# First expert pair of the first expert stage loaded into the idle top of the work buffer, first two experts' loads written outside the loop

### Which function is being tuned?

```python
def ec_moe(h, router_w, router_b, w_gate, w_up, w_down):
    cap = CAPACITY_FACTOR * S // N_EXPERTS          # 32 tokens per expert
    aff = jax.nn.softmax(logits, axis=-1)
    gate, idx = lax.top_k(jnp.swapaxes(aff, 1, 2), cap)
    xg = h[bidx, idx]
    hid = jax.nn.silu(jnp.einsum("becd,edf->becf", xg, w_gate)) * jnp.einsum("becd,edf->becf", xg, w_up)
    y = jnp.einsum("becf,efd->becd", hid, w_down) * gate[..., None]
    return jnp.zeros_like(h).at[bidx, idx].add(y)

def first_block(...):
    for l in range(DEPTH):                           # DEPTH = 2
        ...                                          # adaln, mixer (Fourier and convolution, or attention)
        x = x + gate * ec_moe(h, router_w[l], router_b[l], moe_w_gate[l], moe_w_up[l], moe_w_down[l])
    return rms_norm(x, final_norm_g)
```

### Which lines change?

The first gate pair of the first expert stage (pieces P_MOE_A and P_MOE_A + 1) is loaded into `work[:, TOP:W]`, without a wait for a place, and counted on the semaphore `x_loaded`. All later pieces take the ring places two earlier (`ring_at`), so the first up pair takes the place that the first gate pair had. The loads of the stage's first two experts are written out ahead of SyncE's loop, which runs 7 turns in both expert stages. A later wait on `x_loaded` counts one transfer more.

```diff
+BESIDE = (P_MOE_A,)
...
+        def beside(n):
+            return any(n0 <= n < n0 + 2 for n0 in BESIDE)
+        def ring_at(n):
+            return n - sum(min(max(n - n0, 0), 2) for n0 in BESIDE)
...
         def slot(n):
-            return ring[:, n % SLOTS, :]
+            return beside_ring(n) if beside(n) else ring[:, ring_at(n) % SLOTS, :]
...
         def place_free(sp, n, more=0):
-            sp.wait_ge(S("piece_used"), n - SLOTS + 1 + more)
+            first = n - SLOTS
+            while beside(first) or ring_at(first) > ring_at(n) - SLOTS:
+                first -= 1
+            sp.wait_ge(S("piece_used"), first + 1 + more)
...
+        aside = {P_MOE_A: work[:, TOP:W]}
...
-                with sp.Fori(0, E // 2) as i:
+                def two(e0, done, n0):
                     for u in range(2):
-                        e = 2 * i + u
+                        e = e0 + u
...
                                 n = n0 + 12 * u + 4 * q + 2 * s
-                                place_free(sp, n + 1, BODY * i)
+                                if beside(n):
+                                    sp.dma_start(pair(n), w[s][:, 0, q]).then_inc(S("x_loaded"), 16)
+                                    continue
+                                place_free(sp, n + 1, done)
                                 load_pair(sp, n, w[s][:, 0, q])
...
+                two(0, 0, n0)
+                with sp.Fori(0, E // 2 - 1) as i:
+                    two(2 * i + 2, BODY * i, n0 + BODY)
...
-                    pe.wait_ge(S("x_loaded"), 48)
+                    pe.wait_ge(S("x_loaded"), 64)
```

More of the change, by code:

```diff
@@ L270, in build, with beside_ring, arrived @@
         ss, inv, rstd, root = small[:, 0:2], small[:, 2:4], small[:, 4:6], small[:, 6:8]
+        def beside(n):
+            return any(n0 <= n < n0 + 2 for n0 in BESIDE)
+        def ring_at(n):
+            return n - sum(min(max(n - n0, 0), 2) for n0 in BESIDE)
+        def beside_ring(n):
+            n0 = max(n0 for n0 in BESIDE if n0 <= n)
+            return aside[n0][:, PIECE * (n - n0):PIECE * (n - n0 + 1)]
         def slot(n):
-            return ring[:, n % SLOTS, :]
+            return beside_ring(n) if beside(n) else ring[:, ring_at(n) % SLOTS, :]
+        def arrived(n):
+            return S(f"loaded{ring_at(n) % SLOTS}")
         def second_of_pair(n):
@@ L280, in loaded @@
         def loaded(pe, n, rounds=0):
-            transfers = sum(not second_of_pair(m) for m in range(n % SLOTS, n + 1, SLOTS))
-            pe.wait_ge(S(f"loaded{n % SLOTS}"), 16 * (transfers + rounds))
+            if beside(n):
+                pe.wait_ge(S("x_loaded"), 16 * (1 + sum(n0 <= n for n0 in BESIDE)))
+                return
+            transfers = sum(not second_of_pair(m) and not beside(m) and (ring_at(n) - ring_at(m)) % SLOTS == 0
+                            for m in range(n + 1))
+            pe.wait_ge(arrived(n), 16 * (transfers + rounds))
         def place_free(sp, n, more=0):
-            sp.wait_ge(S("piece_used"), n - SLOTS + 1 + more)
+            first = n - SLOTS
+            while beside(first) or ring_at(first) > ring_at(n) - SLOTS:
+                first -= 1
+            sp.wait_ge(S("piece_used"), first + 1 + more)
         def load(sp, n, src):
             sp.dma_start(slot(n).rearrange("p (k f) -> p k f", k=src.shape[1]), src)\
-              .then_inc(S(f"loaded{n % SLOTS}"), 16)
+              .then_inc(arrived(n), 16)
         def pair(n):
-            return ring[:, n % SLOTS:n % SLOTS + 2, :].rearrange("p a (k f) -> p (a k) f", k=2)
+            if beside(n):
+                return aside[n].rearrange("p (k f) -> p k f", k=4)
+            return ring[:, ring_at(n) % SLOTS:ring_at(n) % SLOTS + 2, :].rearrange("p a (k f) -> p (a k) f", k=2)
         def load_pair(sp, n, src):
-            sp.dma_start(pair(n), src).then_inc(S(f"loaded{n % SLOTS}"), 16)
+            sp.dma_start(pair(n), src).then_inc(arrived(n), 16)
         def ada_at(g):
@@ L1992, in experts @@
                             n = n0 + 12 * u + 8 + kp
-                            place_free(sp, n, BODY * i)
+                            place_free(sp, n, done)
                             load(sp, n, down[:, 0, kp])
+                two(0, 0, n0)
+                with sp.Fori(0, E // 2 - 1) as i:
+                    two(2 * i + 2, BODY * i, n0 + BODY)
             experts(P_MOE_A, 0)
```

### Where does the old version spend its time?

How to read it: one execution, slowest core, us unless ns; L and a number is a source line. 1 busy time by engine, 2 the same in 40 slices (tenths; PEclk the granted TensorE clock), 3 DMA queues, 4 the chain that set the end, 5 groups by cost and what they waited for, 6 DMA issues and landing times.

```text
span 1780.0 us, 25847 instructions
## 1 busy us (share of the span) xinstructions
PE 1372.6 (77%) x11312; PEld 745.6 (42%) x11312; DVE 433.2 (24%) x984; ACT 238.4 (13%) x491; POOL 25.7 (1%) x46
## 2 busy tenths in 40 slices
PE   7999666765766689797666666656699877999996
PEld 4655332332323244445332323322346645655553
DVE  1664211013100032643000101000036564211112
ACT  2122000010000021522000000000022323100011
POOL 1000000000000000000000000000020000000000
PEclk9998778788878789998798888787899997999998
DMA  9998999999999997969999999999961303899995
GB/s 376 354 361 311 427 423 426 424 426 424 425 424 427 423 390 259 408 233 399 424 426 423 426 424 427 424 426 424 420 223 68 142 12 107 347 421 421 421 421 216
DMA packets 89486, 640.13 MB, mean 360 GB/s; under 512 B 8509, under 2 KB 8509, under 8 KB 43297
## 3 DMA queue, kind: packets, MB, share of 16 engines
q1 hardware_dynamic: 85712, 625.85, 85.7%
q0 software_dynamic: 3664, 12.64, 2.0%
HBM read 637.40 MB, written 1.96 MB: 359 GB/s over the span
## 4 chain that ended last, share of the span: by engine, by line
DMA 47%; PE 45%; DVE 4%; ACT 2%; issue 1%; SPq 0%; DVEq 0%; ACTq 0%
PE ps L2062 43%; DMA ring<-in_moe_w_up 30%; DMA ring<-in_moe_w_down 13%; DMA ring<-in_ada_w 3%; PE ps L2065 2%; DMA ring<-in_fc_w_in 2%; ACT work L2437 1%; DVE x L2694 1%; DVE tmp L2692 1%; ACT tmp L2437 0%; ACT xn L2437 0%; SPq L290 0%; ACT hT L2437 0%; DVE x L1557 0%; DVE work L1640 0%
## 5 line engine op out<-in xcount | busy, mean ns | idle before, releaser
L2062 PE MATMUL ps<-ring,work 128*32 128x256 f32 (+2 forms) x7728 | 766.6, 464 | 324.6 <-DMA ring<-in_moe_w_gate 148.2
L2062 PEld LDWEIGHTS ps<-ring,work 128*32 128x32 f32 (+2 forms) x7728 | 354.1, 132 | 714.5 <-issue 278.1
L2437 ACT ACTIVATE work<-ps 128x256 f32<-128x256 f32 (+3 forms) x188 | 89.2, 479 | 1201.2 <-PE ps L2062 1009.0
L2828 DVE TENSOR_TENSOR work<-work,ps 128x256 f32<-128x256 f32 x32 | 13.5, 421 | 626.0 <-ACT work L2437 626.0
L2062 PE MATMUL ps<-work 32*128 32x256 f32 (+6 forms) x1066 | 149.3, 443 | 15.6 <-ACT work L2437 13.7
L2062 PEld LDWEIGHTS ps<-work 32*128 32x128 f32 (+3 forms) x1066 | 86.0, 198 | 75.5 <-issue 55.6
L2062 PE MATMUL ps<-ring,hT 128*128 128x512 f32 (+1 forms) x224 | 90.6, 564 | 2.8 <-ACT hT L2437 1.7
L2062 PE MATMUL ps<-ring,condT 128*32 128x512 f32 x576 | 75.5, 635 | 7.6 <-DMA ring<-in_ada_w 7.5
L2062 PE MATMUL ps<-work,xn 128*128 128x128 f32 (+2 forms) x448 | 69.7, 310 | 3.5 <-DVE work L1837 3.3
L2062 PE MATMUL ps<-hT,ring 128*128 128x256 f32 x288 | 67.4, 395 | 4.4 <-DMA ring<-in_fc_w_in 2.7
L2065 PE MATMUL ps<-const,work 128*128 128x128 f32 (+1 forms) x392 | 62.8, 289 | 10.1 <-ACT work L2437 8.0
(11 more groups left out here) (297 smaller groups left out, 667.9 us busy)
## 6 DMA issues: line engine op xcount, KB each, us to landing
ring<-in_moe_w_gate SPq DMA_DIRECT2D x64, 2048.0 KB, 16.9
ring<-in_moe_w_up SPq DMA_DIRECT2D x64, 2048.0 KB, 17.7
ring<-in_moe_w_down SPq DMA_DIRECT2D x128, 1024.0 KB, 15.9
ring<-in_moe_w SPq DMA_DIRECT2D x102, 1024.0 KB, 10.6
ring<-in_ada_w SPq DMA_DIRECT2D x72, 1024.0 KB, 14.3
ring<-in_w_in SPq DMA_DIRECT2D x10, 1024.0 KB, 16.6
ring<-in_fc_w_in SPq DMA_DIRECT2D x6, 1024.0 KB, 15.7
ring<-in_attn_w_qkv SPq DMA_DIRECT2D x6, 1024.0 KB, 19.9
```

The lines of the kernel that those rows point to most:

```text
L2062: return pe.matmul(out, lhsT, rhs, start=start, stop=stop, skip_group_check=True)
L2437: return nc.scalar.activation(out, in_, f, **kw)
L2828: v.tensor_tensor(hid, act, ps[:, 5, 0:SEQ], ALU.mult).then_inc(S("hid_ready"), 1)
```

### How long did it take before?

| what | before |
|---|---|
| median time of the runs | 1783.56 us |
| profiled execution, its own time | 1781.83 us |
| its span in the trace | 1780.0 us |
| TensorE matmuls busy | 1372.6 us (77%), mean granted clock 0.887 |
| VectorE busy, ScalarE busy | 433.2 us (24%), 238.4 us (13%) |
| read from HBM | 637.40 MB, 359 GB/s over the span |
| chain that ended last | DMA 47%, PE 45%, DVE 4%, ACT 2% |
| gate transfers of the experts | 64 of 2048 KB, 16.9 us median from issue to landing |

### What was expected?

Weight transfers at 425 GB/s were taken to bound the first expert stage; entering it 2 MB ahead saves 4.9 us, so 1783.6 - 4.9 = 1778.7 us, range 1775.5 to 1783.5 us.

### What happened to the run time?

The edit hardly moved the run time (-0.32%).

The changed kernel takes 1781.33 us (median of 20 runs, 1776.52 to 1784.2) against 1785.97 us before (20 runs in the same session). The ratio is 0.9968, 95% interval 0.9960 to 0.9976: 5.7 us less (0.0032 x 1785.97), between 4.3 and 7.1 us. The ratio is not the quotient of the two medians, which differ by 4.6 us.

A forecast was written before the change was run, and what follows sets the result against it.

The forecast's parts named there:

- the stage is bound by transfers: First expert stage: from 400 to 600 us the DMA engines are always busy at 425 GB/s, TensorE works 130 of 200 us.
- time ahead of the stage is free: Ahead of the first expert stage, transfers stand still (7 GB/s from 140 to 145 us); 4 MB needing 9.9 us fill it.
- the queue enters the stage 2.1 MB ahead: First expert stage: each pair is issued one step earlier, so 2.1 MB at 425 GB/s move the stage's end by 4.9 us.
- the gain is kept to the end: After the first expert stage: a TensorE-set stretch (47.34 us) whose loads follow its own progress should keep the 4.9 us.
- the loads outside the loop cost nothing that shows: SyncE: loads written out ahead of the loop cost nothing that shows, since many transfers are outstanding.
- The way to a slower time: 47.34 us TensorE stretch: half clock for 20 us longer loses 10 us, about 1789 us; slower by over 0.5%: 0.06.

### Why the prediction came out, and where its size was off

The main cause is that weights travel in time in which the transfers had stood idle. The change gives the ring two more places for one moment, each of the first pairs is issued one step earlier, and the first expert stage, which runs at the transfers' 425 GB/s, starts with more of its weights already in SBUF. With the new places, the shifted ring and the loads outside the loop all kept, but every load waiting for what it waited for before the change, the kernel took 1785.04 us, 0.9997 of the kernel before (0.9988 to 1.0006), where the change itself gives 0.9968 and, in a second session, 0.9969.

Point by point:

- That the stage is bound by transfers: held. With 2 MB left out in its middle it took 5.1 to 5.3 us less in the trace (529.03 against 534.11 and 534.36 us); 2.10 MB at 425 GB/s are 4.9 us. The timed runs of that kernel do not settle it: 0.9959 of the kernel before (0.9946 to 0.9972) against 0.9969. The Trainium skill's Perfetto Trace Analysis, section Roofline, says that a single active core can go beyond its HBM share and is then bounded by its 16 DMA engines at about 435 GB/s. The trace agrees: 425 GB/s with the engines busy all the time from 400 to 600 us.
- That time ahead of the stage is free: held. From 140 to 145 us the transfers moved 7 GB/s before the change and 354 GB/s after it. When the pair that fills this time was not transferred at all, the timed runs gained nothing (0.9976 of the kernel before, against 0.9969 with the transfer). In its profile the stage was 1.2 to 1.4 us shorter than with the transfer, so the pair's bytes cost little there, but perhaps not nothing.
- That the queue enters the stage 2.1 MB ahead, worth 4.9 us: this is the step that was mis-sized. Around its start (130 to 175 us of the span, or to 180 us) the changed kernel moved 1.41 to 1.57 MB more in one profile and 1.55 to 1.84 MB more in another, and the stage was shorter by 3.44 and 3.69 us (537.80 us before). The prediction looked at one gap and took each later issue for one step earlier without asking whether transfers would then run out again. They did. In the one profile the second up pair went out at 161.95 us, no earlier than the second gate pair before the change (160.62 us), since both wait for a place that TensorE frees in the router's part; what stood ahead of it had landed by then, and 160 to 165 us carried 118 GB/s instead of 234. In the other profile the idle time lies at 170 to 175 us, where the last down pieces wait for their places (193 instead of 329 GB/s). So 1.2 to 1.5 us of the 4.9 us, a quarter to 30%, were missing in the stage. That this late idle time is what keeps the rest is read from the two traces and was not tried by itself.
- That the gain is kept to the end: held in one of two profiles of the changed kernel (4.2 us ahead behind the stage, 4.0 us at the first load of the last expert stage, 3.3 us at the store), but not in the other, which lost 4.9 us behind 1401 us. That was scatter: this profile took 375.32 us there, the same kernel's other execution 371.11 us, the kernel before 370.47 us. The timed runs are what shows that the gain is there at the end; single profiles do not show it safely. In the profile with the first pair left out, 4.3 us of lead at 1269 us had become 0.5 us at 1405 us.
- That the loads outside the loop cost nothing that shows: held, and they bring nothing either, as far as one turn of eight taken out of the loop in each of the two expert stages can tell (the 0.9997 above contains them). The Trainium skill's Runtime: NRT & Kernel Launch, section Instruction fetch mechanics, says that a taken branch can force a fetch and that kernels therefore prefer unrolled code. No effect of it is seen in this run, at 0.1%.
- The way to a slower time, TensorE at half clock in the stretch behind the stage: it did not come. That stretch took 47.73 us, before 47.34 us.

The traces account for 3.4 to 3.7 us of the gain, all of it in the stage. That the stretch ahead of the stage starts some 0.6 us earlier comes from a load at 65 us that the change does not touch; over six profiles of the kernel before, the changed kernel and its variants the start behind that load scatters by 1.4 us. The timed runs show more: 4.6 us by the medians, 5.7 us by the ratio (interval 4.3 to 7.1). So that the predicted 4.9 us lie inside the measured interval is partly luck: a sum that was 1.2 to 1.5 us too large for the stage met a total that is larger than the stage's own gain. Where the remaining 1 to 2 us come from, or whether they are scatter, stays open. The predicted time, 1778.7 us, is 2.6 us under the measured 1781.33 us mostly because it was counted down from 1783.56 us, the median of three runs; twenty runs of the kernel before gave 1785.97 us.

### What carries over to other kernels?

Idle transfer time just ahead of a stretch bound by transfers can be turned into time at the rate of that stretch, if there is any space for the bytes; even a buffer that is free only for a moment will do. Work out the gain from the net bytes that are moved by the time the bound stretch begins, not from the length of the gap that is filled: follow each later issue to the event that frees its place, since the queue can run dry again a few microseconds later. A control that keeps the new places and takes back only the earlier waits tells in one run whether timing or layout made the difference.

### What did the runs show of the hardware that was not expected?

Two profiled executions of the same changed kernel differ by 4.6 us in span (1781.3 and 1776.7 us), nearly the whole effect in question. Two groups of matmuls in their chains show 3.1 us of it (7.42 and 11.25 us against 5.83 and 9.70 us), in stretches in which TensorE's mean granted clock is lower. The longer execution; columns: stretch, length, busy us of PE, PEld, DVE, ACT, POOL, mean granted clock, DMA share, GB/s:

```profile
1400.50:1420.50 20.00, 18.56 (x100) 13.46 (x99) 11.09 (x19) 4.98 (x13) 0.00 (x0) 0.91 0.80 315
...
1440.50:1460.50 20.00, 17.16 (x72) 10.18 (x71) 10.32 (x19) 5.89 (x15) 0.32 (x1) 0.91 0.07 26
```

and the shorter one:

```profile
1400.50:1420.50 20.00, 17.78 (x106) 13.24 (x104) 12.35 (x21) 5.46 (x14) 0.00 (x0) 1.00 0.79 315
...
1440.50:1460.50 20.00, 17.83 (x73) 10.08 (x74) 8.37 (x17) 5.24 (x14) 0.00 (x0) 1.00 0.06 22
```

A mean of 0.91 is a stretch partly at 1.2 and mostly at 2.4 GHz. For an effect of a third of a per cent, one profile's total says nothing; marks around the stage and repeated timed runs do.
